# The last 128 output rows of a gated encoder layer, worked in three column pieces and stored in two halves

### What is the reference?

```python
merged = jax.nn.sigmoid(r_a) * y_a + jax.nn.sigmoid(r_b) * y_b
x = x + merged @ w_o                       # w_o: (1024, 1024)
y = x * lax.rsqrt(jnp.mean(x * x, axis=-1, keepdims=True) + 1e-6) * final_g
```

### Which lines change?

In the last tile, the finish of the third subtile is now issued ahead of everything of the fourth. The fourth goes through a new function: its columns are cut into pieces of 512, 256 and 256, each with a PSUM bank, an add, a square and a partial sum of its own; the partial sums are chained on GpSimd; each piece is multiplied by `final_g` before the root is known; then VectorE scales one half and ScalarE the other, and each half is stored from its own queue (SyncE's and ScalarE's).

```diff
--- before.py
+++ after.py
@@ -565,9 +565,55 @@
                   [("x", xk), krs, "fg_row"], [("x", xk)])
             out_ops.append(dma("sp", dst, xr[xk][:, :], [("x", xk)], [], "y%d" % xk, "store"))
 
+
+        def out_last(t, s, xk):
+            x = xr[xk]
+            pieces = ((0, 512), (512, 256), (768, 256))
+            banks = [next_ps() for _ in pieces]
+            ys = [next_tmp() for _ in range(2)]
+            acc, kacc, scal, kscal = None, None, EPS, []
+            for (c0, n), (bank, bk) in zip(pieces, banks):
+                def mm(e, c0=c0, n=n, bank=bank):
+                    ins = None
+                    for kc in range(8):
+                        ins = e.matmul(out=bank[:, 0:n], lhsT=t.mg[:, kc, s * P:(s + 1) * P],
+                                       rhs=Wo[:, c0 // 512, kc, c0 % 512:c0 % 512 + n], start=(kc == 0),
+                                       stop=(kc == 7))
+                    return ins
+                S.add("pe", mm, [("Wo", c0 // 512)] + t.kmg, [bk])
+            for (c0, n), (bank, bk) in zip(pieces, banks):
+                kx_ = ("xl", c0)
+                S.add("dve", lambda e, c0=c0, n=n, bank=bank: e.tensor_tensor(
+                    out=x[:, c0:c0 + n], in0=bank[:, 0:n], in1=x[:, c0:c0 + n], op=ALU.add), [bk, ("x", xk)], [kx_])
+                ss, kss = stat()
+                S.add("act", lambda e, c0=c0, n=n, ss=ss: e.activation(
+                    out=junk[:, c0:c0 + n], in_=x[:, c0:c0 + n], func=AF.Square, accum_out=ss), [kx_], [kss, "junk"])
+                tt, ktt = stat()
+                S.add("pool", lambda e, ss=ss, tt=tt, scal=scal: e.tensor_scalar(
+                    out=tt, in0=ss, scalar1=1.0 / D, scalar2=scal, op0=ALU.mult, op1=ALU.add), [kss] + kscal, [ktt])
+                scal, kscal = tt, [ktt]
+                y, ky = ys[c0 // 512]
+                S.add("dve", lambda e, c0=c0, n=n, y=y: e.tensor_tensor(
+                    out=y[:, c0 % 512:c0 % 512 + n], in0=x[:, c0:c0 + n], in1=fg_row[:, c0:c0 + n], op=ALU.mult),
+                    [kx_, "fg_row"], [ky, ("yl", c0)])
+            rs, krs = stat()
+            S.add("pool", lambda e: e.tensor_tensor(out=rs, in0=scal, in1=neghalf, op=ALU.pow), kscal + ["neghalf"],
+                  [krs])
+            rows = yp_d[t.row0 + s * P:t.row0 + (s + 1) * P, :]
+            S.add("dve", lambda e: e.tensor_scalar(out=x[:, 0:512], in0=ys[0][0][:, 0:512], scalar1=rs, scalar2=None,
+                                                   op0=ALU.mult), [ys[0][1], krs, ("xl", 0)], [("xo", 0)])
+            S.add("act", lambda e: e.activation(out=x[:, 512:1024], in_=ys[1][0][:, 0:512], func=AF.Copy, scale=rs),
+                  [ys[1][1], krs, ("xl", 512), ("xl", 768)], [("xo", 1)])
+            out_ops.append(dma("sp", rows[:, 0:512], x[:, 0:512], [("xo", 0)], [], "yl0", "store"))
+            out_ops.append(dma("act", rows[:, 512:1024], x[:, 512:1024], [("xo", 1)], [], "yl1", "store"))
+
         def stage_O(t, xks, last, then=None):
             pend = None
             for s in range(t.ns):
+                if last and s == t.ns - 1:
+                    out_finish(t, pend)
+                    out_last(t, s, xks[s])
+                    return
                 o = out_sub(t, s, xks[s], last and s == 0)
                 if pend is not None:
                     out_finish(t, pend)
```

### Where does the old version spend its time?

How to read it: one execution, slowest core, us unless ns; L and a number is a source line. 1 busy time by engine, 2 the same in 40 slices (tenths; PEclk the granted TensorE clock), 3 DMA queues, 4 the chain that set the end, 5 groups by cost and what they waited for, 6 DMA issues and landing times.

```text
span 839.0 us, 13040 instructions; the slowest of 8 cores (835.6 to 839.0 us)
## 1 busy us (share of the span) xinstructions
PE 803.9 (96%) x4032; PEld 389.4 (46%) x4032; DVE 496.7 (59%) x813; ACT 271.1 (32%) x454; POOL 110.2 (13%) x277
## 2 busy tenths in 40 slices
PE   5779899999999999999999999999999999999996
PEld 3536445844444444444444444444444444444442
DVE  3457734666654675568564765557555756466435
ACT  3232322334232424233333324143423423242322
POOL 2362000221011201020001101020002001110001
PEclk9979999999999999999999999999999999999999
DMA  8959980553013220404022401413040501320202
GB/s 193 191 82 178 170 208 1 89 222 142 1 38 114 100 101 15 137 29 173 1 56 95 170 33 26 126 74 127 5 132 22 196 1 38 113 101 1 102 1 100
DMA packets 50949, 77.74 MB, mean 93 GB/s; under 512 B 33257, under 2 KB 33385, under 8 KB 50626
## 3 DMA queue, kind: packets, MB, share of 16 engines
q1 hardware_dynamic: 46176, 63.07, 23.5%
q0 software_dynamic: 4560, 13.76, 10.2%
q10 hardware_dynamic: 146, 0.08, 0.1%
HBM read 64.82 MB, written 18.50 MB: 99 GB/s over the span
## 4 chain that ended last, share of the span: by engine, by line
PE 78%; DVE 10%; issue 4%; DMA 4%; ACT 1%; SPq 1%; POOL 1%; DVEq 0%; POOLq 0%; ACTq 0%
PE ps L353 62%; PE ps L539 14%; DVE tmp L438 6%; DMA Wo<-xh 4%; SPq L269 1%; DVE pa L445 1%; PE ps L494 1%; DVE fa L463 1%; ACT junk L555 1%; DVE carry L456 1%; DVE xr L551 1%; DVE tmp L427 0%; POOL stats L301 0%; DVEq L106 0%; ACT tmp L426 0%
## 5 line engine op out<-in xcount | busy, mean ns | idle before, releaser
L353 PE MATMUL ps<-hT,Win 128*128 128x512 bf16 (+1 forms) x2304 | 493.0, 368 | 0.0
L353 PEld LDWEIGHTS ps<-hT,Win 128*128 128x128 bf16 x2304 | 224.4, 98 | 237.8 <-issue 1.8
L526 DVE TENSOR_TENSOR tmp<-ps,tmp 128x512 f32<-128x512 f32 (+1 forms) x72 | 47.6, 662 | 141.7 <-PE ps L353 136.8
L299 POOL TENSOR_SCALAR stats<-stats 128x1 f32<-128x1 f32 (+1 forms) x103 | 21.3, 207 | 692.9 <-ACT junk L309 360.7
L539 PE MATMUL ps<-Wo,mg 128*128 128x512 bf16 x512 | 111.8, 379 | 0.0
L518 ACT ACTIVATE tmp<-ps 128x512 f32<-128x512 f32 (+1 forms) x72 | 41.3, 573 | 147.3 <-PE ps L353 136.5
L539 PEld LDWEIGHTS ps<-Wo,mg 128*128 128x128 bf16 x512 | 50.1, 98 | 60.2
L551 DVE TENSOR_TENSOR xr<-ps,xr 128x512 f32<-128x512 f32 x68 | 46.7, 689 | 45.5 <-PE ps L539 41.4
L353 PE MATMUL ps<-fa,Wa 128*128 128x512 bf16 x256 | 66.5, 383 | 0.3 <-DVE fa L463 0.3
L353 PE MATMUL ps<-s_bf,Wb 128*128 128x512 bf16 x256 | 66.2, 381 | 0.0
L438 DVE TENSOR_TENSOR tmp<-tmp 128x512 f32<-128x512 f32 (+9 forms) x90 | 60.2, 669 | 9.8 <-DVE tmp L438 0.5
(11 more groups left out here) (97 smaller groups left out, 509.1 us busy)
## 6 DMA issues: line engine op xcount, KB each, us to landing
xr<-xp SPq DMA_DIRECT2D x64, 512.0 KB, 6.8
yp<-xr SPq DMA_DIRECT2D x32, 512.0 KB, 2.7
Win<-w_in POOLq DMA_DIRECT2D x18, 512.0 KB, 15.8
Wo<-w_o POOLq DMA_DIRECT2D x2, 1024.0 KB, 38.5
xr<-xs SPq DMA_DIRECT2D x3, 512.0 KB, 8.2
Wa<-w_a POOLq DMA_DIRECT2D x4, 256.0 KB, 30.3
Wb<-w_b POOLq DMA_DIRECT2D x4, 256.0 KB, 31.6
ys<-xr SPq DMA_DIRECT2D x2, 512.0 KB, 3.0
```

Of the source, the lines that this page charges most:

```text
L353: ins = e.matmul(out=bank[:, 0:cols_n], lhsT=l, rhs=r, start=(i == 0), stop=(i == n - 1))
L526: S.add("dve", lambda e: e.tensor_tensor(out=sa[:, 0:T], in0=ya[:, 0:T], in1=sa[:, 0:T], op=ALU.mult), [kya, ksa], [ksa])
```

### How long did it take before?

| | |
|---|---|
| times of three runs, us | 893.07, 840.46, 841.17 (median 841.17) |
| the profiled execution's own time, us | 840.58 |
| its span on the slowest core, us | 839.0 (cores: 835.6 to 839.0) |
| PE busy | 803.9 us, 96% |
| DVE busy | 496.7 us, 59% |
| ACT busy | 271.1 us, 32% |
| POOL busy | 110.2 us, 13% |
| chain that ended last, by engine | PE 78%, DVE 10%, issue 4%, DMA 4%, ACT 1%, SPq 1%, POOL 1% |

### What was expected?

TensorE was taken to bound the kernel until its last matmul at 831.3 us, so only the end could change: 2.0 - 0.2 = 1.8 us longer on about 840.8 us gives 842.6 us, range 840.2 to 845.2.

### What happened to the run time?

About level: a run takes 0.17% more time than it did.

With the change the kernel takes 842.91 us (median of 21 runs, lowest 841.33), the kernel before 841.44 us (median of 21, lowest 840.46). The ratio is 1.0017 with a 95% interval of 1.0010 to 1.0024: about 1.4 us longer, small but clear of the noise. The interval leaves disturbed runs out.

The account below looks back on a forecast made before the run.

Parts of the forecast that it names:

- VectorE would be held up: Last tile, VectorE: third subtile's finish, needing a root that comes at 831.06, runs 831.2 to 832.5 ahead of fourth's adds.
- the operations in a row behind the finish: VectorE from 832.5 us: six adds and multiplies in program order; last add ends near 835.4 instead of 832.2.
- the chain behind it would be shorter than before: Behind the last add: wait and square 0.7, GpSimd 1.1, wait and scale 0.8 us; ready at 838.0, before 835.96.
- two queues would give 0.2 us back: Final store, before 512 KB in 2.6 us: same bytes over two queues, 0.2 us saved.
- The sum: End of the kernel: 2.0 us later scaling less 0.2 us from the stores, 1.8 us longer.
- the base of 840.8 us: Whole kernel before the change, taken as about 840.8 us; the 1.8 us is added to it.
- The way to a time that is not slower: Tail: chained multiplies and adds closer together, ScalarE's and VectorE's halves fully overlapped, half-size stores 1 us sooner: 840.5 us.
- the pieces shorten the steps: Fourth subtile: 256-column add 0.42 us for 0.69, 256-column square about 0.38 for 1.06, scaling by halves about 0.65 for 1.28.

### Why was the prediction right?

The main cause: the change moved the finish of the third subtile (its scaling by the root and by `final_g`) ahead of the fourth's adds in VectorE's program, and that finish has to wait for a root that GpSimd delivers late. With this one statement moved in the kernel before, and nothing else, the kernel took 1.0020 times as long (1.0010 to 1.0030); the whole change takes 1.0017 times as long (1.0010 to 1.0024), and the change with the finish put back behind the fourth's adds 1.0000 times (0.9991 to 1.0008). The end of the last scaling, counted from the first matmul of the last projection, shows both halves of the change apart:

| us | finish behind the fourth's adds | finish ahead of them |
|---|---|---|
| whole width, one store | 18.63 (before) | 20.38 |
| pieces, two stores | 18.71 | 20.46 (the change) |

Down either column the pieces change 0.08 us; along either row the order costs 1.75 us. But the two 0.08 are not one effect. With the finish ahead, the pieces end the last add 1.20 us later (17.79 for 16.59), and the chain behind it is 1.12 us shorter (2.67 for 3.79). With the finish behind, the last add ends 0.34 us later (15.18 for 14.84), and the chain is 0.26 us shorter (3.53 for 3.79), since one of GpSimd's sums then lay beside the finish and took 1.54 us. So in the lower row the order holds the last add up by 2.61 us, of which a chain without that long sum gives 0.86 back.

- That VectorE would be held up. The prediction said that the finish would run from 13.9 to 15.2 us from that matmul, and that the fourth's first add would start behind it. It ran from 13.91 to 15.19, and the add started at 15.11, where it had started at 12.50 before. So operands of the fourth subtile lay ready while VectorE sat idle for 1.32 us ahead of the finish: it took up its program in order. The Trainium skill's page "PSUM — Partial Sum Buffer", section "Engine vs sequencer instructions", calls its queue strictly first in, first out; the trace agrees.
- That the operations in a row behind the finish would bring the last add to an end at 18.1 us. (The prediction speaks of six; five of them reach to the last add, as its own list has it.) It was 17.79, since an operation that needs nothing of the one ahead started some 0.08 us before that one's end (in the trace after the change the first add starts at 832.81 us, and the finish ahead of it ends at 832.89). That is the term that was mis-sized most, by 0.28 us. Of the row, the multiplies between the adds cost the end 0.45 us: with them issued behind the adds it came at 20.01 us instead of 20.46.
- That the chain behind it would be shorter than before: predicted 0.7 for wait and square, 1.1 for GpSimd, 0.8 for wait and scaling. It was 0.66, 1.20 and 0.81 us. The scaling ended at 20.46 us, predicted near 20.7.
- That two queues would give 0.2 us back, which the prediction gave without a row to size it. They gave 0.15 us, on the slowest core and in the mean of the eight.
- The sum. Predicted were 1.8 us; the traces of the slowest cores differ by 1.67 us in the tail, and the medians of the runs by 1.47. That the predicted 842.6 us come within 0.3 us of the measured 842.91 is in part luck: the base of 840.8 us, taken from two runs, lay 0.6 us under the median of 841.44, and the difference was 0.3 us too large.
- The way to a time that is not slower asked for three things. Operations did run closer together, and the two halves of the scaling did overlap; but the stores would have had to land 1 us sooner, and from the last scaling to the end it was 2.91 us after 3.06.

The prediction said that the pieces shorten the steps, and for the chain behind the last add this held (2.67 us after 3.79). But by themselves the pieces did not shorten the tail: with the finish in its old place it ended at 18.71 us against 18.63, ratio 1.0000 (0.9991 to 1.0008). The finish then ran beside GpSimd's partial sum, which took 1.54 us for 0.27. With the finish moved behind the fourth's scaling, the pieces ended that scaling at 17.86 us, 0.77 us sooner than before, but the third subtile's own finish and store then came last. What the pieces would be worth with the finish out of the way of both was not tried.

### What carries over to other kernels?

On an engine that works in order, look not only at how long an operation is but at what it waits for: one that waits for a chain elsewhere, placed ahead of ones that are ready, costs its wait and its length to everything behind it. A tail is best judged by the places of its steps, counted from a fixed event in the same trace; here they agreed to 0.02 us over eight cores, where the time of the whole kernel could not tell the change (tail of 20.46 us, ratio 1.0017) from the change with its multiplies issued behind the adds (20.01 us, ratio 1.0017). And before a chain is cut into more, smaller steps on several engines, see which operations will come to lie beside each other.

### What did the runs show of the hardware?

- GpSimd's one-column sum takes 0.19 us, or 0.27 us with its second scalar from memory, while no VectorE operation with two inputs from SBUF lies beside it. It took 0.54 us beside a 0.42 us multiply of that kind, and 1.54 us beside the 1.28 us finish and the 0.42 us multiply right behind it, to 0.01 us the same on all eight cores; with the finish moved behind the fourth subtile's scaling the 1.54 went back to 0.54. In these the sum ended 0.05 us behind the VectorE operation; with the multiplies issued behind the adds, another of 0.54 us ended 0.13 us behind one. In the kernel before, a sum beside a finish took 0.69 us instead of 0.19 and ended 0.05 us behind it. The Trainium skill's page "SBUF — State Buffer", section "Who interferes with whom", says that a VectorE instruction with two SBUF inputs contends with a GpSimd instruction that reads SBUF. The trace agrees, and most of the delay counted: of the 1.00 us more in the sum, 0.85 us came through to the last scaling. The recorded start does not tell which operation is held: a sum that started 0.07 us ahead of such a multiply was lengthened, while GpSimd's power for a root, started 0.10 us ahead of one, kept its 0.55 us.
- Scaling 512 f32 columns by one value per partition, SBUF to SBUF, took 0.48 us on VectorE and 0.72 us on ScalarE, so the halves were not even: ScalarE's ended 0.23 us later.
